# The RWKV core of a three-layer block: eight tiles written out in place of engine loops

## The edit

The loops over the tiles on TensorE, ScalarE, VectorE and GpSimd become loops of the Python program: the instructions of every tile are written out, and every semaphore wait has a constant for its value. The registers that held those values, and the waits on `const_loaded` (long since met) placed beside them, go. The order of the instructions on each engine stays. SyncE keeps its loop.

```diff
         @block.gpsimd
         def _(pool):
-            with pool.Fori(0, DT) as j:
+            for j in range(DT):
...
-                gate_there = act.to_reg(q * 3 + 3)
-                fixed_wait(act)
-                act.wait_ge(lora_done, gate_there)
+                act.wait_ge(lora_done, q * 3 + 3)
...
-                            if not isinstance(j, int):
+                            if j:
                                 act.wait_ge(tile_done, j)
                             prep_inputs(j + 1)
...
-            with act.Fori(0, DT - 1) as j:
+            for j in range(DT - 1):
                 core(j)
                 natural_copy(j + 1, 0)
...
-            with dve.Fori(0, DT - 1) as j:
+            for j in range(DT - 1):
                 core(j)
                 masks(j + 1)
                 gated_output(j)
...
-                        inverse_before = count(j * 2 * LEVELS + (2 * (lv - 1) + p + 1))
-                        blocks_off = count(j * 2 * LEVELS + (2 * (lv - 1) + p + 1))
-                        fixed_wait(pe)
-                        pe.wait_ge(off_ready, blocks_off)
+                        inverse_before = j * 2 * LEVELS + (2 * (lv - 1) + p + 1)
+                        pe.wait_ge(off_ready, j * 2 * LEVELS + (2 * (lv - 1) + p + 1))
                         pe.wait_ge(inv_ready, inverse_before)
...
-                        before_chunk = pe.to_reg(j * (NCH - 2) + (ch - 1)) if ahead else (NCH - 2) * j + ch - 1
-                        fixed_wait(pe)
-                        pe.wait_ge(state_ready, before_chunk)
+                        pe.wait_ge(state_ready, j * (NCH - 2) + (ch - 1))
...
-            with pe.Fori(0, DT - 1) as j:
+            for j in range(DT - 1):
                 core(j)
                 front(j + 1, j)
             core(DT - 1, False)
```

More of the change, by code:

```diff
@@ L1494, in bonus_sums @@
                 pe.matmul(bank[7][:, :], const("head_ones"), rkr[:, :], start=True, stop=True).then_inc(rkrsum_ready, 1)
-            def count(value):
-                return value if isinstance(value, int) else pe.to_reg(value)
             def turn(b, src):
@@ L1521, in front @@
                             variance_of(last)
-                        all_natural = count(q * 4 + 4)
-                        fixed_wait(pe)
-                        pe.wait_ge(natural, all_natural)
+                        pe.wait_ge(natural, q * 4 + 4)
                     if last is not None and (p, n) == (0, 3):
-                        fixed_wait(pe)
                         pe.wait_ge(ystd_ready, last + 1)
@@ L1558, in core @@
                     if lv == 1:
-                        all_masked = count(j * 8 + 8)
-                        fixed_wait(pe)
-                        pe.wait_ge(masked, all_masked)
+                        pe.wait_ge(masked, j * 8 + 8)
                         for c in range(TT):
@@ L1642, in core @@
                 mm.then_inc(y_inner, 1)
[L1643 to L1648, removed]
+                pe.wait_ge(tr_ready, j * 2 + 2)
+                pe.wait_ge(rhat_ready, j * 2 + 2)
+                pe.wait_ge(gain_ready, j * 2 + 2)
+                pe.wait_ge(y_inner, j + 1)
                 for ch in range(1, NCH):
                     if ch > 1:
-                        before_chunk = pe.to_reg(j * (NCH - 2) + (ch - 1)) if ahead else (NCH - 2) * j + ch - 1
-                        fixed_wait(pe)
-                        pe.wait_ge(state_ready, before_chunk)
+                        pe.wait_ge(state_ready, j * (NCH - 2) + (ch - 1))
                     before = gain if ch == 1 else states
```

## The computation

```python
def _rwkv7_step(S, inp):
    r, w, k, v, a, b = inp
    sa = jnp.einsum('bhvk,bhk->bhv', S, a)
    S = S * w[:, :, None, :] + sa[..., None] * b[:, :, None, :] + v[..., None] * k[:, :, None, :]
    y = jnp.einsum('bhvk,bhk->bhv', S, r)
    return S, y
...
    S0 = jnp.zeros((B, H, N, N), f32)
    _, y = lax.scan(_rwkv7_step, S0, seq)
    y = jnp.moveaxis(y, 0, 1)
    mean = jnp.mean(y, axis=-1, keepdims=True)
    var = jnp.mean(jnp.square(y - mean), axis=-1, keepdims=True)
    yn = ((y - mean) * lax.rsqrt(var + LNX_EPS)).reshape(B, T, D) * lnx_w + lnx_b
    bonus = (jnp.sum(rh * kh * r_k, axis=-1, keepdims=True) * vh).reshape(B, T, D)
    out = ((yn + bonus) * g).astype(x.dtype)
```

## The kernel as it stood

| | us |
|---|---|
| median of 3 runs | 2709.41 |
| lowest and highest | 2703.95, 2716.04 |
| time of the profiled execution | 2716.26 |
| span of the profiled execution | 2714.5 |
| TensorE matmul busy | 2434.7 (90%) |
| VectorE busy | 1370.8 (51%) |
| ScalarE busy | 1007.8 (37%) |
| GpSimd busy | 57.1 (2%) |

### Profiler output for the unedited kernel

The page is one execution under the profiler, slowest core; times in us unless marked ns, Lnnn a source line. Parts: engine busy times, 40 slices in busy tenths (PEclk is TensorE's granted clock), DMA queues, the critical chain, the costliest instruction groups (busy, mean ns, idle before and its releaser), DMA issues.

```text
span 2714.5 us, 39248 instructions
## 1 busy us (share of the span) xinstructions
PE 2434.7 (90%) x14870; PEld 1838.7 (68%) x14870; DVE 1370.8 (51%) x2180; ACT 1007.8 (37%) x1581; POOL 57.1 (2%) x84
## 2 busy tenths in 40 slices
PE   5988878787799999779999899999786899999998
PEld 3866666665578888555455678888563588788886
DVE  4465565664374545564444274545535433444444
ACT  4564333431352323344344352323324443432222
POOL 0001111111000000000000000000000000000000
PEclk8996686877899999886667999999896799999999
DMA  3210000000423232110001123232120033232321
GB/s 123 94 49 7 5 6 6 6 5 2 149 76 102 93 101 81 51 32 14 15 19 51 62 78 101 93 101 81 58 74 0 22 94 106 89 100 93 98 90 60
DMA packets 53839, 168.94 MB, mean 62 GB/s; under 512 B 6992, under 2 KB 12240, under 8 KB 53584
## 3 DMA queue, kind: packets, MB, share of 16 engines
q1 hardware_dynamic: 53712, 167.08, 18.9%
HBM read 164.96 MB, written 2.10 MB: 62 GB/s over the span
## 4 chain that ended last, share of the span: by engine, by line
PE 79%; DVE 13%; ACT 4%; issue 3%; DMA 0%; DVEq 0%; SPq 0%; ACTq 0%
PE bank L1429 57%; PE bank L1724 2%; PE bank L1555 2%; PE bank L1448 2%; PE bank L1747 2%; PE bank L1741 2%; PE bank L1727 1%; DVE rstd L834 1%; PE bank L1789 1%; PE bank L1577 1%; PE bank L1781 1%; PE bank L1501 1%; PE bank L1599 1%; DVE x L852 1%; DVE tmp L849 1%
## 5 line engine op out<-in xcount | busy, mean ns | idle before, releaser
L1429 PE MATMUL bank<-a_hi,w_hi 128*128 128x512 f32 x1504 | 605.2, 402 | 42.2 <-DVE w_lo L828 20.6
L1429 PE MATMUL bank<-a_hi,w_lo 128*128 128x512 f32 x1504 | 590.6, 393 | 0.0
L1429 PE MATMUL bank<-a_lo,w_hi 128*128 128x512 f32 x1504 | 590.2, 392 | 0.0
L828 DVE TENSOR_TENSOR w_lo<-w_raw,w_hi 128x1024 fp32r<-128x1024 f32 (+3 forms) x336 | 371.8, 1109 | 319.1 <-ACT w_hi L458 313.1
L458 ACT ACTIVATE w_hi<-w_raw 128x1024 fp32r<-128x1024 f32 (+3 forms) x336 | 320.3, 958 | 181.6 <-PE bank L1429 179.5
L1429 PEld LDWEIGHTS bank<-a_hi,w_hi 128*128 128x128 f32 x1504 | 285.2, 190 | 123.6 <-issue 41.6
L1429 PEld LDWEIGHTS bank<-a_hi,w_lo 128*128 128x128 f32 x1504 | 285.8, 190 | 63.6 <-issue 6.5
L1429 PEld LDWEIGHTS bank<-a_lo,w_hi 128*128 128x128 f32 x1504 | 285.4, 190 | 60.1
L1429 PE MATMUL bank<-b_hi,w_hi 128*128 128x512 f32 x688 | 277.8, 404 | 18.2 <-DVE b_lo L886 18.2
L1429 PE MATMUL bank<-b_hi,w_lo 128*128 128x512 f32 x688 | 268.8, 391 | 0.0
L1429 PE MATMUL bank<-b_lo,w_hi 128*128 128x512 f32 x688 | 268.7, 390 | 0.0
(11 more groups left out here) (284 smaller groups left out, 3136.9 us busy)
## 6 DMA issues: line engine op xcount, KB each, us to landing
w_raw<-in_f0gu SPq DMA_DIRECT2D x44, 512.0 KB, 3.3
w_raw<-in_f1gu SPq DMA_DIRECT2D x44, 512.0 KB, 3.3
w_raw<-in_f2gu SPq DMA_DIRECT2D x44, 512.0 KB, 3.3
w_raw<-in_f0dn SPq DMA_DIRECT2D x16, 512.0 KB, 3.3
w_raw<-in_f1dn SPq DMA_DIRECT2D x16, 512.0 KB, 3.3
w_raw<-in_mix SPq DMA_DIRECT2D x16, 512.0 KB, 3.3
w_raw<-in_f2dn SPq DMA_DIRECT2D x16, 512.0 KB, 3.3
w_raw<-in_in SPq DMA_DIRECT2D x10, 512.0 KB, 3.3
```

The costliest lines, as they stand in the source:

```text
L828: dve.tensor_tensor(w_lo[r][:, 0:n, :], raw[r][:, 0:n, :], w_hi[r][:, 0:n, :].bitcast(F32), ALU.subtract).then_inc(w_split[r], 1)
L1429: mm = pe.matmul(bank[r][:, :], w[r][:, k, :], a[:, k, :], start=(k == 0 and n == 0), stop=(k == kt - 1 and n == 2))
```

## Expected

It took VectorE's gated output, not TensorE's jump, to bound the seam between tiles. 2 us won on six jumps against 2 us lost in each of three or four tiles gave about +4 us: 2713 us, range 2692 to 2736.

## On the chip

About level: a run takes 0.42% more time than it did.

The written-out kernel takes 2719.41 us (median of 20 runs, 2713.57 to 2724.31) against 2708.59 us before (20 runs, 2696.98 to 2724.15): a ratio of 1.0042, 95% interval 1.0029 to 1.0056. It is slower by 0.42%, about 11 us.

What follows compares the result with a forecast made beforehand.

Steps and rivals of the forecast that it cites:

- Both terms of the sum: Six jumps removed win 2 us; the lower clock loses 2 us in each of three or four tiles; together about +4 us.
- The jump is off the path: At TensorE's jump back, 4.71 us idle is not on the path; VectorE's gated output is, so TensorE waits after level 1.
- The gain per jump: Between the store of z_t and TensorE's key sums: at most 1.22 us winnable per jump, taken as 0.3; six give 2 us.
- the constant waits were covered already: Waits in the loops on values already constant: claimed to be hidden already, so no gain was counted for them.
- The clock's price: Key sums and decay product fall more often into TensorE's lower clock: 2 us lost in each of three or four tiles.
- The strongest way to the other side: TensorE keeps the higher clock through the shorter tile; six tiles each fall 5 us, ending about 2680 us; chance of faster 0.22.

## Looking back

### Why the prediction held, and where its terms were off

The forecast was 2713 us (2692 to 2736), most likely within half a per cent; measured were 2719.41 us, 0.42% above the 2708.59 of before. The mechanism was right: the jump's idle time is not on the path, it moves behind level 1, and the clock takes back more than the jump's end gives. Both terms of the sum (2 us won, 6 to 8 us lost) were several times too small, and they nearly cancel; that the sum came so close is in part luck.

*The main cause.* In the seam between two tiles TensorE must be idle for 4 to 5 us, since VectorE works through the previous tile's gated output (from a reciprocal to the store of z_t) before ScalarE may square the next keys, and TensorE's key sums, the first products that wait for it, may start. With the loop, the jump back to its start put this idle time ahead of level 1, the first level of the tile's inverse, whose products are not on the path then; in four of the six profiled tiles the clock was back at the higher level when the key sums ran. Written out, level 1 comes first, TensorE idles 4.8 us behind it, and in all six tiles everything from the key sums to the end of level 5 (28 us) runs at 0.50 of full speed. With four products that nobody reads put into that wait the clock stayed at full speed through it, the tile fell from 57.9 to 52.7 us and the kernel to 2682.31 us, 0.9881 of the kernel before that was run beside it. With a constant wait that put the idle time ahead of level 1 again, no jump, half of the tiles regained the clock and the kernel took 2710.4 us. With TensorE alone written out it took 2729.13 us, with all but TensorE written out 2696.79 us. So the loss is TensorE's idle time, by its place, and neither the waits against registers nor the other engines' code. The Trainium skill, "TensorE: Matmul & The Clock Gate", section "Loop structure matters more than you think", says that the loop nest decides whether matmuls keep the full clock. The trace agrees in part: the same 14870 matmuls were busy 9.1 us longer (2443.8 against 2434.7) with the idle time moved, but their order, the nest itself, is the same in both kernels.

*The jump is off the path.* The prediction said that removing 4.71 us of idle time per jump would win little, because VectorE's gated output ends last. That held: TensorE waits 4.81 us elsewhere.

*The gain per jump, put at 0.3 us and 2 us in all, was right for the wait that it priced, and missed the rest.* Between the store of z_t and the key sums a tile at the lower clock had 1.22 us and now has 0.89: the 0.3 us. But such a tile went from about 61.2 to 57.9 us, 3.3 us in all. The gated output itself is 0.87 us shorter (5.41 against 6.28 us from the reciprocal to the start of its last operation). From the start of the key sums to that of the bonus sums, a product behind level 5, it takes 26.27 us in place of 27.22. Timelines of the kernel before, of the kernel after, and of the one with TensorE alone written out, whose key sums began at 297.08, 292.63 and 292.78:

```profile
324.30 2.07 PE L1494 MATMUL bank<-rw_rkr,consts 128*128 128x512 f32 x2
```

```profile
318.90 2.07 PE L1492 MATMUL bank<-rw_rkr,consts 128*128 128x512 f32 x2
```

```profile
319.96 2.07 PE L1494 MATMUL bank<-rw_rkr,consts 128*128 128x512 f32 x2
```

With TensorE alone written out this stretch stays at 27.18 us, so its gain belongs to the other engines' code. The state chain, which carries a tile's state from chunk to chunk, gives some 0.4 us more (steps of 0.72 in place of 0.80 us). What is left differs from tile to tile; in the first one it is 1.4 us in the stretch that begins with the transposes, which there ran at the full clock.

*That the constant waits were covered already was wrong where they lie on the path.* VectorE's gated output lost 0.4 us to its loop's code: with TensorE alone written out, where no mask of GpSimd runs beside it, it takes 5.81 us against 5.41. And on TensorE each step of the state chain had, beside its wait, a second wait that had long been met. Timeline of the kernel before, in its last tile, where all values are constants but that second wait is there:

```profile
661.33 0.33 PE L1658 MATMUL bank<-rw_states,rw_trans 64*64 64x64 f32 x4 [0.42 <-DVE rw_states L1124]
...
662.13 0.33 PE L1658 MATMUL bank<-rw_states,rw_trans 64*64 64x64 f32 x4 [0.35 <-DVE rw_states L1124]
```

and of the kernel after, in the same tile:

```profile
663.85 0.33 PE L1636 MATMUL bank<-rw_states,rw_trans 64*64 64x64 f32 x4 [0.33 <-DVE rw_states L1122]
...
664.57 0.33 PE L1636 MATMUL bank<-rw_states,rw_trans 64*64 64x64 f32 x4 [0.27 <-DVE rw_states L1122]
```

The step falls from 0.80 to 0.72 us without any register in either. This was read from the traces, not tried by itself. In the kernel with TensorE's loop kept the step was 0.80, with TensorE alone written out 0.72, so it belongs to TensorE's side.

*The clock's price, put at 2 us in three or four tiles, was mis-sized.* The count was right in the profiled executions, where four more tiles met the lower clock. The price thought of two products only. The lower clock lasts until after level 5, so a tile that misses it loses much more: 61.2 against 54.8 us before, a difference of 6.4. Four tiles went from 54.6 us on average to 57.9 (13 us lost), two from 61.2 to 57.9 (7 us won). The sum is 6.8 us lost between the first and the last reciprocal. Some 3.3 us were won ahead of the first one, where the first tile's key sums took 1.10 in place of 2.07 us; why is open.

*The strongest way to the other side*, that TensorE would keep the full clock through the seam and end at 2680 us, did not come, but its price was about right: with the wait filled the kernel took 2682.31 us.

*What stays open.* The two profiled executions differ by 3.1 us in span, the medians by 10.8. The profiled execution of before (2716.26 us) lay 7.7 us above its median, so other executions of it probably had more tiles at the higher clock. Their mean granted clock fits: 0.882 in the profiled one, 0.886 in one of 2708.59 us; over the executions of before that ran beside the experiments it goes from 0.894 at 2696.55 us to 0.877 at 2726.14 us, while the 20 of the written-out kernel lie between 0.873 and 0.880. The spread fits too: 27 us over 20 runs before, 11 after. No trace of a faster execution of before shows the tiles themselves, and what decides whether a tile of the loop regains the clock is open.

### What to carry to other kernels

Idle time that TensorE must spend somewhere was not free here: its place decided which products ran at the lower clock (2.04 against 1.10 us for the key sums). Before removing a stall off the path, see where the idle time goes and whether the products behind its new place are on the path; here, filling the new gap with products that nobody reads was worth more (37 us by the two medians, 44 by the ratios 1.0042 and 0.9881) than anything that the removed stall could give. And a change to several engines is best tried in parts: three of these four, tried together, were a gain, and the fourth outweighed them.

### What the hardware showed that was not expected

The clock can fall behind a stretch of sparse products, just before it matters. Windows of the kernel before, first tile: the state chain, then the transposes behind it.

```profile
333.00:339.00 6.00, 3.73 (x100) 2.96 (x90) 2.90 (x9) 0.00 (x0) 0.00 (x0) 0.97 0.01 3
339.00:343.00 4.00, 4.00 (x21) 3.32 (x18) 0.00 (x0) 2.45 (x5) 0.00 (x0) 0.61 0.02 4
```

and of the kernel after, in the same tile, with its shorter steps:

```profile
329.00:333.80 4.80, 3.01 (x52) 2.17 (x52) 2.13 (x7) 0.00 (x0) 0.00 (x0) 1.00 0.02 3
333.80:337.00 3.20, 3.20 (x36) 2.48 (x34) 0.68 (x2) 2.15 (x5) 0.00 (x0) 1.00 0.00 0
```

In that tile the clock fell behind the chain before (0.61) and stayed at 1.00 after. The shorter steps do not decide it: in the other five tiles of the kernel after, with the same steps of 0.72 us, the first transposes took 1.11 us, as in most tiles before, and with TensorE alone written out two of the three sets in that tile took 1.06 us. What decides it is open.

GpSimd's masks of the inverse slowed VectorE where they met it. With TensorE's loop kept and the other engines written out, level 1 comes later and the masks fall into the gated output; timeline of that kernel:

```profile
286.55 1.80 POOL L449 TENSOR_TENSOR rw_off<-rw_ab,consts 128x256 f32<-128x256 f32 x2 [5.52 <-PE bank L1553]
...
287.88 1.01 DVE L1059 TENSOR_TENSOR rw_k_inv<-rw_cum,k_t 128x512 f32<-128x512 f32 x1
```

The same operation in the kernel after, with the masks done earlier:

```profile
290.32 0.69 DVE L1059 TENSOR_TENSOR rw_k_inv<-rw_cum,k_t 128x512 f32<-128x512 f32 x1
```

From the reciprocal to the start of the gated output's last operation it makes 5.92 against 5.41 us. With the loops the masks met it too (0.97 us for the same operation in the first tile), so this is part of what the written-out kernel won. The Trainium skill, "SBUF — State Buffer", section "Who interferes with whom", says that a VectorE instruction with two inputs in SBUF contends with a GpSimd instruction that reads SBUF. The trace agrees: 1.01 against 0.69 us for the sum above, which has two such inputs.
